# A two-block model on eight cores: other places and order for the weight loads of the second block, and an expert search in two steps

**Profiler page.** How to read it: one execution, slowest core, us unless ns; L and a number is a source line. 1 busy time by engine, 2 the same in 40 slices (tenths; PEclk the granted TensorE clock), 3 DMA queues, 4 the chain that set the end, 5 groups by cost and what they waited for, 6 DMA issues and landing times.

```text
span 706.2 us, 10229 instructions; the slowest of 8 cores (692.5 to 706.2 us)
## 1 busy us (share of the span) xinstructions
PE 562.6 (80%) x4060; PEld 431.7 (61%) x4060; DVE 361.1 (51%) x716; ACT 301.9 (43%) x501; POOL 397.9 (56%) x224
## 2 busy tenths in 40 slices
PE   2998999999999999999999999899778571032224
PEld 1766798986988888888856777689545230010101
DVE  1446465806646666665754235699830024774230
ACT  3643765847465556555576345456213002010001
POOL 1977673273798988898837455575100005657420
PEclk9999999999999999999999999999878767555556
DMA  8796732182889888877646899728999975999993
GB/s 232 202 296 230 202 103 78 62 255 72 248 259 255 237 223 240 236 225 221 194 135 168 227 294 345 218 74 257 315 344 330 335 283 174 310 332 331 325 330 109
DMA packets 44415, 164.37 MB, mean 233 GB/s; under 512 B 5248, under 2 KB 5648, under 8 KB 43344
## 3 DMA queue, kind: packets, MB, share of 16 engines
q1 hardware_dynamic: 32592, 116.75, 55.1%
q0 software_dynamic: 11344, 44.36, 19.3%
q10 hardware_dynamic: 432, 2.62, 1.2%
HBM read 162.53 MB, written 1.18 MB: 232 GB/s over the span
## 4 chain that ended last, share of the span: by engine, by line
PE 61%; DMA 21%; DVE 7%; ACT 5%; issue 3%; POOL 2%; SPq 0%; DVEq 0%; POOLq 0%; ACTq 0%
PE ps L1180 58%; DMA big<-in_peer_v,big 10%; DMA ring<-in_stream 8%; POOL big L519 2%; DMA own_ints<-in_own_ints 1%; DMA big<-in_peer_u,big 1%; ACT ring_hi L1697 1%; PE ps L1473 1%; DVE ps L2188 1%; POOL ring_lo L1244 1%; DVE big L2193 1%; PE ps L1320 0%; DVE big L996 0%; ACT L1714 0%; ACT h_both L1710 0%
## 5 line engine op out<-in xcount | busy, mean ns | idle before, releaser
L1244 POOL TENSOR_TENSOR ring_lo<-ring,ring_hi 128x1024 fp32r<-128x1024 f32 x128 | 312.0, 2461 | 156.9 <-ACT ring_hi L1697 156.5
L1180 PE MATMUL ps<-big 128*32 128x256 f32 (+11 forms) x1308 | 144.0, 421 | 118.0 <-DMA big<-in_peer_v,big 50.6
L1180 PE MATMUL ps<-h_both,ring_hi 128*128 128x512 f32 (+1 forms) x800 | 219.6, 346 | 1.8 <-DVE h_both L1972 1.8
L1180 PEld LDWEIGHTS ps<-big 128*32 128x32 f32 (+6 forms) x1308 | 73.3, 148 | 175.4 <-DMA big<-in_peer_v,big 49.1
L1697 ACT CAST ring_hi<-ring 128x1024 fp32r<-128x1024 f32 x128 | 132.4, 1051 | 96.1 <-DMA ring<-in_stream 95.9
L1180 PE MATMUL ps<-h_both,ring_lo 128*128 128x256 f32 x608 | 170.9, 281 | 0.0
L1180 PEld LDWEIGHTS ps<-h_both,ring_hi 128*128 128x128 f32 x800 | 137.9, 190 | 28.4 <-issue 8.9
L1180 PEld LDWEIGHTS ps<-h_both,ring_lo 128*128 128x128 f32 x608 | 115.3, 190 | 0.4
L1180 PE MATMUL ps<-ring_hi,h_both 128*128 128x512 f32 (+1 forms) x320 | 83.2, 345 | 1.1 <-ACT ring_hi L1697 0.7
L519 POOL DMA_INDIRECT big<-in_peer_u,big x32 | 30.0, 939 | 80.1 <-DVE big L1130 63.7
L1158 DVE CUSTOM_DVE_ANT_0 big<-big,ps 128x1024 f32<-128x1024 f32 x32 | 37.6, 1219 | 50.9 <-DMA big<-in_peer_u,big 50.9
(11 more groups left out here) (289 smaller groups left out, 606.8 us busy)
## 6 DMA issues: line engine op xcount, KB each, us to landing
ring<-in_stream SPq DMA_DIRECT2D x144, 512.0 KB, 6.0
big<-in_stream SPq DMA_DIRECT2D x58, 512.0 KB, 9.5
high_ring<-in_stream SPq DMA_DIRECT2D x10, 512.0 KB, 22.2
late_ring<-in_stream SPq DMA_DIRECT2D x8, 512.0 KB, 19.1
big<-in_cmp_values POOLq DMA_DIRECT2D x2, 1024.0 KB, 18.0
x<-in_x SPq DMA_DIRECT2D x2, 512.0 KB, 8.2
big<-in_fdecay POOLq DMA_DIRECT2D x1, 1024.0 KB, 6.5
big<-in_w POOLq DMA_DIRECT2D x1, 1024.0 KB, 10.0
```

The source lines that it names most:

```text
L1180: return nc.tensor.matmul(out, lhsT, rhs, start=start, stop=stop, skip_group_check=True)
L1244: P.tensor_tensor(rest_place(h), raw_place(h), rounded_place(h).bitcast(fp32), ALU.subtract).then_inc(S["split_lo"], 1)
```

**Old kernel.**

- time, median of 3 runs: 727.69 us (713.52 to 730.37)
- the profiled execution's own time: 708.01 us
- span of its slowest core (core 3): 706.2 us
- spans of the eight cores: 692.5 to 706.2 us
- PE, DVE, ACT, POOL busy: 562.6, 361.1, 301.9, 397.9 us
- mean granted TensorE clock of core 3: 0.898 of full speed
- HBM read: 162.53 MB, 232 GB/s over the span

**Reference program.**

```python
import jax, jax.numpy as jnp
D_MODEL, SEQ, PEER_HEADS, PEER_TOPK, PEER_NKEYS = 1024, 256, 8, 16, 128
...
def peer_ffn(xn, w_q, subkeys, u_tab, v_tab):
    """PEER: 8 heads, product keys (2 x 128 sub-keys), top-16 per half -> 256 -> top-16."""
...
        qh = (xb @ w_q).astype(jnp.float32).reshape(T, PEER_HEADS, 2, PEER_QDIM // 2)
        s = jnp.einsum('thpc,hpnc->thpn', qh, sk)
        s1, i1 = lax.top_k(s[:, :, 0], PEER_TOPK)
        s2, i2 = lax.top_k(s[:, :, 1], PEER_TOPK)
        cand_s = (s1[..., :, None] + s2[..., None, :]).reshape(T, PEER_HEADS, PEER_TOPK * PEER_TOPK)
        cand_i = (i1[..., :, None] * PEER_NKEYS + i2[..., None, :]).reshape(T, PEER_HEADS, PEER_TOPK * PEER_TOPK)
        top_s, pos = lax.top_k(cand_s, PEER_TOPK)
        experts = jnp.take_along_axis(cand_i, pos, axis=-1)
        g = jax.nn.softmax(top_s, axis=-1).astype(xb.dtype)
        u = jnp.take(u_tab, experts, axis=0)
        v = jnp.take(v_tab, experts, axis=0)
        act = jax.nn.gelu(jnp.einsum('td,thkd->thk', xb, u)) * g
        return jnp.einsum('thk,thkd->td', act, v)
...
def hybrid_mixer(xn, w_in, lb, ...):
    proj = jnp.einsum('bld,dc->blc', xn, w_in)
    q, zf_fwd, zf_bwd, inp, og, hy, gates = jnp.split(proj, IN_SPLITS, axis=-1)
    # o: gated linear recurrence in both directions over q, the two decays and inp
    y_a = jnp.einsum('blc,cd->bld', (o * jax.nn.silu(og.astype(f32))).astype(xn.dtype), w_branch_a)
    hy = centred_short_conv(hy, conv_w, conv_b)
    x0, x1, v = jnp.split(hy, 3, axis=-1)
    y_b = x0 * bidirectional_fftconv(v * x1, h_f, h_b, hyena_bias)
    y_b = jnp.einsum('blc,cd->bld', y_b, w_branch_b)
    merged = jax.nn.sigmoid(g_a) * y_a + jax.nn.sigmoid(g_b) * y_b
    return jnp.einsum('bld,de->ble', merged, w_out)

def second_block(x, ...):
    h = x + hybrid_mixer(rmsnorm(x, norm_mix_g[0]), w_in[0], ...)
    h = h + peer_ffn(rmsnorm(h, norm_ffn_g[0]), peer_w_q[0], ...)
    return rmsnorm(h, norm_final_g)

def reference(x, ...):
    x = first_block(x, ...)      # retention + sparse attention, then a gated convolutional FFN
    return second_block(x, ...)
```

**Change tried.** Own weights get more places and other ones. Their loads are issued in the order in which places come free (OWN_BEHIND): the gates and query 3 go in behind a few of the hyena slots and not beside each, and the load order, the sets of loads that share a semaphore and the data waits (DATA_GONE) change with it. Room is made by moving small areas, by a second buffer for the normed rows and by using one area for the decays of both directions. The product u = v * x1 is made slot by slot, the decay work of VectorE is ordered anew, and YI is written over UR. The search gives the first 8 experts of a head from the best 8 of each half, then the other 8 in a second step; both heads are searched before any dot product; a gather waits for its 8 experts. The last 8 gathers have tiles of their own, no longer shared with earlier ones. GpSimd waits for the last weight half before the first gather. The output is stored by one DMA and not by four, and VectorE reads two registers later.

```diff
@@ -76,18 +76,30 @@
     return [ZONE + unit for unit in units]
 
 
-ZONES_OF = {("x0", 0): zone(7, 8), ("x0", 1): zone(28, 29), ("x0", 2): zone(14, 15), ("x0", 3): zone(11, 31),
-            ("query", 0): zone(16, 17), ("query", 1): zone(26, 27), ("query", 2): zone(18, 23), ("query", 3): zone(2, 3),
-            ("gate_b", 0): zone(28, 29), ("gate_b", 1): zone(12, 13), ("gate_b", 2): zone(16, 17), ("gate_b", 3): zone(26, 27),
-            ("output_gate", 0): zone(18, 23), ("output_gate", 1): zone(28, 29), ("output_gate", 2): zone(12, 13),
-            ("output_gate", 3): zone(16, 17), ("gate_a", 0): zone(18, 23), ("gate_a", 1): zone(16, 17),
-            ("gate_a", 2): zone(18, 23), ("gate_a", 3): zone(24, 25), ("branch_b", 0): zone(14, 15),
-            ("branch_b", 1): zone(2, 3), ("branch_b", 2): zone(16, 17), ("branch_b", 3): zone(18, 23),
-            ("out", 0): zone(24, 25), ("out", 1): zone(2, 3), ("out", 2): zone(16, 17), ("out", 3): zone(28, 29),
-            ("peer", 0): zone(12, 13)}
-
-DATA_GONE = {("gate_b", 1): ("x_stored", 16), ("gate_a", 3): ("y_spectrum", 2), ("branch_b", 0): ("y_spectrum", 2),
-             ("branch_b", 1): ("keys_ready", 4), ("out", 3): ("keys_ready", 8), ("peer", 0): ("spectrum_product", 3)}
+PLACES_OF = {("x0", 0): zone(7, 8), ("x0", 1): zone(20, 21), ("x0", 2): zone(14, 15), ("x0", 3): zone(11, 31),
+             ("query", 0): zone(16, 17), ("query", 1): zone(26, 27), ("query", 2): zone(28, 29), ("query", 3): zone(18, 23),
+             ("gate_b", 0): zone(4, 5), ("gate_b", 1): zone(2, 3), ("gate_b", 2): zone(12, 13), ("gate_b", 3): zone(14, 15),
+             ("output_gate", 0): zone(16, 17), ("output_gate", 1): zone(26, 27), ("output_gate", 2): zone(28, 29),
+             ("output_gate", 3): zone(18, 23), ("gate_a", 0): zone(4, 5), ("gate_a", 1): zone(14, 15),
+             ("gate_a", 2): zone(16, 17), ("gate_a", 3): zone(28, 29), ("branch_b", 0): zone(6, 7),
+             ("branch_b", 1): zone(18, 23), ("branch_b", 2): zone(4, 5), ("branch_b", 3): zone(24, 25),
+             ("value", 0): (0, 1), ("value", 1): zone(14, 15), ("value", 2): (2, 3), ("value", 3): zone(16, 17),
+             ("branch_a", 0): (6, 7), ("branch_a", 1): (8, 9), ("branch_a", 2): (10, 11), ("branch_a", 3): (12, 13),
+             ("out", 0): (14, 15), ("out", 1): (4, 5), ("out", 2): zone(28, 29), ("out", 3): zone(2, 3),
+             ("peer", 0): zone(6, 7), ("peer", 1): zone(4, 5), ("peer", 2): zone(24, 25), ("peer", 3): (0, 1),
+             ("peer", 4): (2, 3), ("peer", 5): zone(16, 17), ("peer", 6): (6, 7), ("peer", 7): (8, 9)}
+
+DATA_GONE = ((("query", 3), 1, "xn_transposed", 12), (("gate_b", 2), 0, "x_stored", 16), (("gate_b", 2), 0, "xn_ready", 6),
+             (("gate_b", 1), 0, "kernel_spectrum", 4), (("branch_b", 0), 0, "spectrum_product", 2),
+             (("branch_b", 3), 0, "y_spectrum", 1), (("out", 3), 0, "keys_ready", 8))
+
+
+OWN_BEHIND = {("hyena", 2): [("gate_b", 0), ("gate_b", 2), ("gate_b", 1), ("query", 3)], ("hyena", 4): [("gate_b", 3)],
+              ("hyena", 6): slots("output_gate", 2), ("hyena", 7): [("output_gate", 2)], ("decay", 0): [("output_gate", 3)],
+              ("decay", 1): [("gate_a", 0)], ("decay", 2): [("gate_a", 1)], ("decay", 3): [("gate_a", 2)],
+              ("decay", 5): [("gate_a", 3), ("branch_b", 0)], ("decay", 6): [("branch_b", 1)],
+              ("decay", 7): slots("branch_b", 4)[2:] + [slot for name in ("value", "branch_a", "out") for slot in slots(name, 4)]
+              + slots("peer", 8)}
 
 
...
     place = {h: h % RING for h in range(2 * W_SECOND)}
     ring = [h for h in range(2 * W_SECOND, LAST_FULL + 1) if not whole(h)]
     place.update((h, (2 * W_SECOND + n) % RING) for n, h in enumerate(ring))
-    for slot, zones in ZONES_OF.items():
-        place.update(zip(slot_halves(slot), zones))
-    six = [(place[LAST_FULL] + 1 + n) % RING for n in range(RING)]
-    rest = [h for h in range(LAST_FULL + 1, 2 * NSLOT) if h not in place]
-    place.update(zip(rest, [*six, *LATE_PLACES, *HIGH_PLACES] * 2))
...
 
 
 PLACE = places()
 
 
-def issue_order():
...
-    order = []
-    for h in range(2 * NSLOT):
-        if h in early:
-            continue
-        order.append(h)
-        n, odd = divmod(h - (2 * W_FFN + 7), 4)
-        if odd == 0 and 0 <= n < len(early):
-            order.append(early[n])
-    return order
-
-
-ISSUED = issue_order()
+def data_gone(h):
+
+    return [(name, value) for slot, half, name, value in DATA_GONE if h in slot_halves(slot)[half:]]
...
         return LAST_FULL + 1
-    if PLACE[h] in zone(7, 8, 28, 29, 14, 15, 11, 31, 16, 17, 26, 27, 18):
+    if PLACE[h] in zone(7, 8, 20, 21, 28, 29, 14, 15, 11, 31, 16, 17, 26, 27, 18):
         return 2 * W_FFN
-    return 2 * W_SECOND + (PLACE[h] in zone(2, 3))
-
-
-def data_gone(h):
-
-    return [gone for slot, gone in DATA_GONE.items() if h in slot_halves(slot)]
+    return 2 * W_SECOND
+
+
+def issue_order():
+
+    early = own_halves("x0", 4) + own_halves("query", 4)[:7]
+    order = []
+    for h in range(2 * W_SECOND):
+        order.append(h)
+        n, odd = divmod(h - (2 * W_FFN + 7), 4)
+        if odd == 0 and 0 <= n < len(early):
+            order.append(early[n])
+    for full in slots("hyena", 8) + slots("decay", 8):
+        for slot in [full] + OWN_BEHIND.get(full, []):
+            order += [h for h in slot_halves(slot) if h not in early]
+    return order
+
+
+ISSUED = issue_order()
 
 
 TOGETHER = ([[p] for p in range(RING)] + [[p, p + 1] for p in range(RING, ZONE, 2)]
-            + [zone(*pair) for pair in ((16, 17), (18, 23), (2, 3), (24, 25), (14, 15), (12, 13), (26, 27), (28, 29))])
+            + [zone(*units) for units in ((16, 17), (18, 23), (2, 3), (4, 5), (28, 29), (14, 15), (12, 13, 6, 7), (26, 27, 24, 25))])
 
 
 NARRIVED = len(TOGETHER) + 1
...
         xn = area(20016, TOK, D)
+        xn_second = area(22528, TOK, D)
         SCR = 22064
...
 
-        CONV = area(SCR, 3, 2, 256)
+        CONV = area(22528, 2, 2, 256)
 
         ffn_hi = over_memory("ffn_hi", big_at + 4 * 4096, [128, 4, SEQ])
...
         SK, QTOK2 = Z(11, 2048), area(15360, 2, 2, 128)
         QT = area(15872, 4, 4, OWN)
 
-        TILE_OF = [n % 16 for n in range(2 * PICKS - 8)] + [8, 10, 12, 14, 0, 2, 4, 6]
+        LAST = 2 * PICKS - 8
+        TILE_OF = [n % 16 for n in range(LAST)] + list(range(16, 24))
+
+        def last_user(n):
+
+            if n < LAST:
+                return n - 16 if n >= 16 else None
+            return (n | 1) - 16 if n < 2 * PICKS - 1 else None
 
         def gathered_by(n):
 
-            pair = TILE_OF[n] // 2
-            last = n if n >= 2 * PICKS - 8 else n | 1
-            name, before = LOADED_BEFORE[pair]
-            return S[name], before + 16 * sum(tile // 2 == pair for tile in TILE_OF[:last + 1])
-
-        def last_user(n):
-
-            return max((before for before in range(n) if TILE_OF[before] == TILE_OF[n]), default=None)
+            if n == 2 * PICKS - 1:
+                return S["peer_tables_loaded"], 64
+            shared = n if n < LAST else last_user(n)
+            name, before = LOADED_BEFORE[TILE_OF[shared] // 2]
+            together = 2 if n != 2 * PICKS - 2 else 1
+            return S[name], before + 32 * (shared // 16 + 1) + 16 * together * (n >= LAST)
 
         def used(table, k):
...
-        EQ = area(26624, 2, 16, 16)
+        EQ, CS8 = area(26624, 512), area(27200, 64)
         DOTS, ACTS = area(27136, PICKS), area(27168, PICKS)
         DIAGS = area(27648, PICKS, OWN)
         TILES = [area(first, D) for first in (0, 1024, 2048, 3072, 6144, 7168, 8192, 9216, 10240, 11264, 12288, 13312,
-                                              24576, 25600, 28672, 29696)]
+                                              24576, 25600, 28672, 29696, 4096, 5120, 16384, 17408)]
+        TILES += [high_ring[:, p, :] for p in range(4)]
 
...
@@ -507,13 +523,15 @@
             pool.wait_ge(S["y_spectrum"], 2)
             pool.dma_start(X_AGAIN, dram["residual"]).then_inc(S["tables_loaded"], 16)
 
-            pool.wait_ge(S["half_multiplied"], 2 * SLOT["branch_b", 3] + 2)
+            pool.wait_ge(S["half_multiplied"], 2 * SLOT["value", 1] + 2)
             pool.dma_start(FINAL, dram["final"]).then_inc(S["peer_tables_loaded"], 16)
             pool.dma_start(flat(SPREAD), dram["spread"]).then_inc(S["peer_tables_loaded"], 16)
             pool.dma_start(SK, dram["subkeys"]).then_inc(S["peer_tables_loaded"], 16)
 
+            last = 2 * NSLOT - 1
+            pool.wait_ge(arrived[arrives_at(last)[0]], 16 * loads(last))
             for n, (table, k) in enumerate(GATHERS):
-                pool.wait_ge(S["experts_ready"], k // 16 + 1)
+                pool.wait_ge(S["experts_ready"], k // 8 + 1)
                 if last_user(n) is not None:
                     pool.wait_ge(*used(*GATHERS[last_user(n)]))
...
@@ -829,6 +847,8 @@
 
                 ahead_of("decay", j, 5)
```

(185 more changed lines are left out.)

7 lines of the change are left out of this document (2 added, 5 removed).

**Predicted.** Bounds in turn: TensorE in the wide products, the weight stream at the end of the own weights, DMA engines in the gathers. Terms 9 + 4 + 6 + 2 + 1 = 22 us off; predicted 704 us, range 686 to 717.

**Effect.** Change in run time: -3.6%.

The kernel after takes 688.85 us (median of 4 runs, 686.61 to 721.3), the kernel before beside it 721.11 us (median of 4, 713.52 to 730.37). The ratio, after to before, is 0.9637 with a 95% interval of 0.9591 to 0.9683.

What follows compares the result with a forecast made beforehand.

Steps and rivals of the forecast that it cites:

- The own weights: End of the own weights: some 6 MB loaded earlier into more places, 9 us off of a 21.59 us ring load.
- The wide products and u: Wide products around 440 us: better order and u made slot by slot give back at most about 5 us, counted 4.
- The search: Ahead of the gathers: eight experts from 8 x 8 sums in about 4 us, so all gathers move forward 6 us.
- The end: Last gather and store: own tile for the last gather 2 us off, one store and later register reads 1 us.
- The way to the other side: Shared decay area stalls ScalarE, TensorE loses some 15 us, peer products at half clock; near 735 us; slower given 0.04.

**Why the prediction was right in its direction, and near in its sum while each of its terms was off.**

The forecast was 22 us off, 9 from weights that come earlier, 4 from the wide products and u, 6 from the search, 2 from the last gathers' own tiles and 1 from one store and later register reads. The time fell by a ratio of 0.9637, which is 25.9 us between the means of the compared runs of the two kernels (714.0 to 688.1 us).

That the sum came so near is partly luck: what lies ahead of the search gave 15.4 us where 13 were forecast, and what lies behind its start only 1.5 us between the two kernels (123.7 to 122.1 us, medians over the cores) where 9 were. The 704 us itself was 15 us too high. It goes with a time before of about 726 us, where the compared runs of the kernel before average 714.0.

**The main cause.** It is the weight loads of the second block, with the order of VectorE's work beside them: more places, and an issue order that does not hold ready places back. With the search, the last tiles and the store put back, the kernel still stood at a ratio of 0.9683 to the kernel before (0.9618 to 0.9748), and from the transposes of u to the search its cores needed 117.7 us; the full change needs 117.9, the kernel before 133.3. That kernel took 685.3 to 688.2 us, and on the same chip the full change with only the second head searched later took 686.2 to 686.8 us in three of four runs: the rest of the change hardly shows in the whole time. With the loads issued in the order of use again that stretch grew to 125.6 us: the order is worth half of it. How the other half divides between the places and VectorE's new order of work was not taken apart; the shorter waits for VectorE are 1.8 us of it.

**The own weights, 9 us forecast, 13.9 measured.** From the end of the wide products to the search the median core needed 73.1 us before and 59.2 after. The mechanism was the one named: TensorE waited for loads while earlier the DMA engines had idle shares. The term was too small, because I treated the clock as a limit that stays. The waits for loads that vanished are only 7.0 us (median over the cores, from u to the search). As much again, 7.7 us, came from TensorE's busy time, 108.8 to 101.1 us for the same matmuls, as the granted clock of the stretch rose from 0.87 to 0.94. On core 0 it is 106.29 to 100.50 us at 0.89 and 0.95. That the clock rose because the waits between the own products closed is argued from their going together: with the loads in the order of use, where waits for loads of 5.2 us remain, the clock was 0.90 and TensorE was busy 104.9 us.

The Trainium skill says in "TensorE: Matmul & The Clock Gate", in its part on the clock gate, that the clock is halved by default and that activity releases it. The trace agrees: the stretch with fewer waits has the higher mean clock, 0.94 against 0.87.

**The wide products and u, 4 us forecast, 0.7 measured on the median core.** The gap of 4.8 us that the forecast had read was one of the slowest core. It was TensorE's wait for VectorE's product u (3.1 and 1.8 us), and u made slot by slot comes with its end: that core needed 63.5 us from u to the end of the wide products, and every core needs 58.7 after. But six of the eight cores had lost at most 1.7 us there. So the term holds for the two cores that had the gap and not for the others.

**The search, 6 us forecast, 0 to 3 measured.** That eight experts need about 4 us was right: on one core the search began at 555.30 us and the indices were there at 559.5. But the first gather went out at 563.21, since the change has GpSimd wait for the last weight half ahead of all gathers, and with the search begun so early that half was still on its way. The forecast left this wait out. The gather started a median of 7.9 us behind the search, where 10.4 had been before. With the wait moved to the last eight gathers it went out at 4.5 us, but of these 3.4 us only 0.4 to 2.2 were left at the store. From the search to the store the median core needed 123.7 us before and 122.1 after; with the search in one step and all else as after it needed 125.0 us, beside 124.2 for the kernel after on the same chip.

**The end, 3 us forecast, 0 measured.** Own tiles did bring the issue of the last gather forward, from 12 us ahead of the store to 18.6 us on the slowest cores. The data did not come sooner. From the first gather to the store the median is 113.3 us before and 114.5 us after, and 113 to 116 us in every kernel that was run. With the one-step search it is 114.6 us with the last tiles shared and four stores, and 114.1 us, on another chip, with own tiles and one. The 64 gathers move 33.5 MB, and the DMA engines were full already; a gather issued earlier stands longer in the queue. The last gather on the chain landed 8.09 us behind its issue before and 19.09 us after. The rate shows in the DMA view of the 113 us of gathers, of core 0 before,

```profile
DMA packets 9219, 33.60 MB, mean 297 GB/s; under 512 B 1024, under 2 KB 1024, under 8 KB 9216
```

and of the 115 us of core 0 after:

```profile
DMA packets 9220, 33.61 MB, mean 291 GB/s; under 512 B 1024, under 2 KB 1024, under 8 KB 9216
```

The 8.09 us that stood behind the last issue in the chain was read as latency of a late issue, and was the rest of the queue. "DMA: Bandwidth & Descriptors" of the Trainium skill gives about 358 GB/s for one core from HBM (Specifications); the measured 291 to 297 GB/s over the whole stretch, 324 to 329 in 650 to 670 us, are below that.

The one store gained nothing either: from its issue to the end of the span it was 3.7 us after (683.06 to 686.8), and 3.3 us with four stores (702.88 to 706.2).

**The way to the other side** was that ScalarE would wait for VectorE's scans in the shared decay area, and TensorE behind it. It did not come: TensorE had no gap in 440 to 470 us (busy 30.00 of 30 us), and its waits for VectorE fell.

**Why the time gained more than the median core's stages.** From u to the store the median core gained 16.0 us, but the slowest core's store came 19.8 us earlier. Before, the slowest core began its search 7 us behind the median core; after, at most 2. It had been 5.7 us behind at the transposes of u already and lost 4.1 us more than the median core in the wide products, by the waits for u. What held it back ahead of u is open. The rest, up to 25.9 us, is no stage: the profiled execution of the kernel before took 708.01 us, 6 us less than the compared runs' 714.0.

**What to carry to other kernels.**

- In a queue that issues in one fixed order, order the loads by when their places come free, not by when they are used; here that alone was 7.7 us of a 133 us stretch. Count the consumer's clock with it: with 7.0 us of waits closed between its products, the products themselves took 7.7 us less.
- Before a term is given for an earlier issue, look whether the DMA engines have a gap for it. If they are at 0.99, an earlier issue moves the queue and not the end; only an earlier start of the whole stream counts, and then look for what else holds the start back.
- Read a gap on all cores before it is made a term. The 4.8 us in the wide products stood on the slowest core, and the median core could gain only 0.7.
- A safety wait that a change adds can end last because of the same change: here the first gather waited 3.7 us on one core for the last weights, once the work ahead of it was faster.

**What the runs showed of the hardware that was not expected.**

- TensorE's busy time for the same 1174 matmul records was 106.29 us at a granted clock of 0.89 and 100.50 us at 0.95; the product of the two stayed within 93 to 96 us on all 16 cores of both kernels. The two levels of the clock are 1.2 and 2.4 GHz; in the gathers, with TensorE busy 4.85 of 20 us, the row shows 0.50, the lower one, and in the wide products without a gap 1.00.
- On four of the eight cores VectorE's second search was stretched while gathers were being issued: on one of them it took 22 us, from 568.8 to 591.2 us, where the first head's, with the same steps, took 11.3 us (557.35 to 568.6). Its single operations kept their length, and pauses of 0.3 to 3.3 us stood between them; the waits of the other four cores show none of these. The profile names another core or an unknown queue, VectorE itself, or nothing, as what ended them. Their cause stays open.
